# Start-up loads reordered, and attention's gate matmuls in 64-column pairs, in a streaming-encoder block

## The diff under test

The first five weight slots are no longer issued in one go: the x of half 1 is issued after the third slot's load, slots four and five read the last piece of that x, and the tables and the next x come after them. In attention each 128-column gate matmul becomes two of 64 columns that write the two halves of the output partitions, and the pieces are dealt differently: d(k) issues k pieces. In w_out, the scalings of half 0 begin two steps later.

```diff
 (load_first_a1: the two table loads move out of it)
+        def load_tables():
             P.op("sp", dma_fn(biasT[:].rearrange("p h q -> p (h q)"), btd), reads=[B_ring[4]], writes=[B_bias], dma="bia")
             P.op("sp", dma_fn(cct[:], ccd), writes=[B_cc], dma="ccs")
+            load_xp(512, "xpa")
...
-                P.op("pool", dma_fn(ring[:, i, 0:n], wst[:, o:o + n]), writes=[B_ring[i]], dma=f"ring{i}")
+                extra = [B_x[6][1]] if 4 <= nslot[0] <= RING_SLOTS else []
+                P.op("pool", dma_fn(ring[:, i, 0:n], wst[:, o:o + n]), reads=extra, writes=[B_ring[i]], dma=f"ring{i}")
...
-        def by_two(s, one, then=None):
+        def by_two(s, one, then=None, wait=0):
...
-                spread.extend(items)
+                spread.extend([lambda: None] * wait + items)
...
-        def spread_xs(s, gcol):
-            by_two(s, lambda kc: norm_apply(xs_ap(kc, s), B_x[kc][s], hs_ap(kc, s), B_h[kc][s], kc, s, gcol))
+        def spread_xs(s, gcol, wait=0):
+            by_two(s, lambda kc: norm_apply(xs_ap(kc, s), B_x[kc][s], hs_ap(kc, s), B_h[kc][s], kc, s, gcol), None, wait)
...
-            first = [(jp, load_slot(f"GU{f}_{jp}")) for jp in range(head if len(subs) > 1 else 0)]
+            first = []
+            for jp in range(head if len(subs) > 1 else 0):
+                if jp == 3 and loaded is not None:
+                    loaded()
+                first.append((jp, load_slot(f"GU{f}_{jp}")))
             if loaded is not None:
-                loaded()
+                load_tables()
...
                             for kc in range(lo, lo + 2):
-                                w0 = (m % 4) * 1024 + kc * 128
-                                ins = t.matmul(bank_ap(b), ring[:, sl[0], w0:w0 + 128], hs[:, kc, cols],
-                                               start=(kc == 0), stop=(kc == 7))
+                                for e in range(2):
+                                    w0 = (m % 4) * 1024 + kc * 128 + 64 * e
+                                    ins = t.matmul(ps[64 * e:64 * e + 64, b * 512:(b + 1) * 512],
+                                                   ring[:, sl[0], w0:w0 + 64], hs[:, kc, cols],
+                                                   start=(kc == 0), stop=(kc == 7))
...
                 if not i:
-                    d(2)
+                    d(1)
                 issue_S(i)
                 tick()
                 if i:
                     issue_zero(i - 1)
+                    d(1)
                     issue_PV(i - 2)
-                    d(1)
                     issue_PV(i - 1)
...
-                d(5 if last else 3)
+                d(5 if last else 4)
                 issue_PV(i)
...
-                d(1)
                 issue_PV(i + 2)
...
         def loaded():
             load_first_a1()
-            load_xp(512, "xpa")
...
-            to_h3 = lambda s: spread_xs(s, G3)
+            to_h3 = lambda s: spread_xs(s, G3, 2)
```

## The computation

```python
x = x + 0.5 * swiglu(rmsnorm(x, ffn1_norm), ffn1_w_gate, ffn1_w_up, ffn1_w_down)   # D 1024, D_FF 2816
h = rmsnorm(x, mix_norm)
u = h @ w_in                                   # pool channels | q | k | v, 512 each
y_pool = pool_mixer(u_pool, pool_w, pool_scale) @ w_branch_pool
y_attn = chunk_attention(q, k, v, rel_bias) @ w_branch_attn   # 8 heads of 64, chunk 64, own + 8 previous
gates = sigmoid(h @ w_gate + b_gate)           # (B, S, 2, D)
merged = gates[:, :, 0] * y_pool + gates[:, :, 1] * y_attn
x = x + merged @ w_out
x = x + 0.5 * swiglu(rmsnorm(x, ffn2_norm), ffn2_w_gate, ffn2_w_up, ffn2_w_down)
out = rmsnorm(x, final_norm)
```

## Baseline

| what | before |
|---|---|
| median of 3 runs | 1546.6 us |
| profiled execution, its own time | 1545.97 us |
| span of the slowest core in it | 1544.4 us |
| TensorE busy | 1492.5 us (97%), 7342 matmuls |
| VectorE / ScalarE busy | 557.2 us (36%) / 454.4 us (29%) |
| L865, gate pieces in attention | 256 matmuls, 68.4 us busy |
| L951, PV | 512 matmuls of 128 x 64 weights |
| TensorE waits, L429 for ScalarE's squares | 20.8 us, 7 times, longest 7.7 us |
| TensorE waits, L384 for VectorE's scalings | 7.0 us, 8 times, longest 3.8 us |
| TensorE waits, L951 for the division (L966) | 6.4 us, 12 times |
| granted TensorE clock, 45 to 60 us and 60 to 75 us | 0.77 and 0.91 of full |

### Its profile

How to read it: one execution, slowest core, us unless ns; L and a number is a source line. 1 busy time by engine, 2 the same in 40 slices (tenths; PEclk the granted TensorE clock), 3 DMA queues, 4 the chain that set the end, 5 groups by cost and what they waited for, 6 DMA issues and landing times.

```text
span 1544.4 us, 20165 instructions; the slowest of 8 cores (1539.2 to 1544.4 us)
## 1 busy us (share of the span) xinstructions
PE 1492.5 (97%) x7342; PEld 664.4 (43%) x7342; DVE 557.2 (36%) x912; ACT 454.4 (29%) x676; POOL 66.4 (4%) x129
## 2 busy tenths in 40 slices
PE   6799999999999999999999999999999999999997
PEld 2244444444443344444444444444433344444444
DVE  2223234312365565323245311224455464221124
ACT  3312211211337733312222311111356634111112
POOL 0000000000000000000000000000000000000000
PEclk9899999999999999999999999999999999999999
DMA  9673245999741243643264993345421433433323
GB/s 167 167 130 62 47 76 91 181 178 154 129 76 28 56 77 60 136 79 59 48 130 81 174 222 63 55 75 92 76 56 28 77 68 76 75 69 58 62 52 109
DMA packets 32480, 142.85 MB, mean 92 GB/s; under 512 B 2816, under 2 KB 5248, under 8 KB 21888
## 3 DMA queue, kind: packets, MB, share of 16 engines
q0 software_dynamic: 18000, 115.09, 43.0%
q1 hardware_dynamic: 14384, 26.48, 5.6%
HBM read 248.25 MB, written 8.39 MB: 166 GB/s over the span
## 4 chain that ended last, share of the span: by engine, by line
PE 89%; DVE 3%; DMA 3%; issue 2%; ACT 2%; DVEq 0%; SPq 0%; POOL 0%; ACTq 0%; POOLq 0%
PE ps L396 77%; PE ps L384 5%; PE ps L951 3%; DMA xs<-xT 2%; PE ps L865 2%; PE ps L913 1%; DMA ring<-wst 1%; DVE ps L921 1%; DVE hs L501 1%; PE ps L452 1%; PE ps L429 0%; DVE areg L966 0%; ACT L495 0%; DVE xs L649 0%; ACT rtmp L495 0%
## 5 line engine op out<-in xcount | busy, mean ns | idle before, releaser
L396 PE MATMUL ps<-hs,ring 128*128 128x512 bf16 x3672 | 807.4, 380 | 0.4 <-DMA ring<-wst 0.4
L396 PEld LDWEIGHTS ps<-hs,ring 128*128 128x128 bf16 x3672 | 360.5, 98 | 437.6 <-issue 8.4
L396 PE MATMUL ps<-areg,ring 128*128 128x512 bf16 (+1 forms) x2004 | 435.3, 372 | 4.0 <-ACT areg L837 4.0
L581 DVE TENSOR_TENSOR areg<-ftmp,ps 128x512 bf16<-128x512 f32 x198 | 135.8, 687 | 527.7 <-PE ps L396 494.5
L396 PEld LDWEIGHTS ps<-areg,ring 128*128 128x128 bf16 x2004 | 195.7, 98 | 225.2 <-issue 7.6
L579 ACT ACTIVATE ftmp<-ps 128x512 f32<-128x512 f32 x198 | 118.2, 597 | 511.9 <-PE ps L396 498.3
L318 POOL DMA_DIRECT2D ring<-wst x125 | 66.2, 531 | 1417.7 <-PE ps L396 1109.0
L595 DVE SCALAR_TENSOR_TENSOR xs<-ps,xs 128x512 f32<-128x512 f32 x69 | 47.6, 690 | 165.6 <-PE ps L396 139.3
L441 ACT ACTIVATE sqt<-xs 128x512 bf16<-128x512 f32 x56 | 35.3, 630 | 217.1 <-DVE xs L595 217.1
L501 DVE SCALAR_TENSOR_TENSOR hs<-xs,cvt,rtmp 128x512 bf16<-128x512 f32 x80 | 54.6, 746 | 44.4 <-ACT rtmp L497 44.4
L921 DVE TENSOR_TENSOR ps<-ps,biasT 128x512 f32<-128x512 f32 (+1 forms) x80 | 47.1, 590 | 60.0 <-PE ps L913 60.0
(11 more groups left out here) (85 smaller groups left out, 621.3 us busy)
## 6 DMA issues: line engine op xcount, KB each, us to landing
ring<-wst POOLq DMA_DIRECT2D x81, 1024.0 KB, 9.5
ring<-wst POOLq DMA_DIRECT2D x40, 704.0 KB, 7.5
xs<-xT SPq DMA_DIRECT2D x3, 2048.0 KB, 25.2
outT<-xs SPq DMA_DIRECT2D x12, 512.0 KB, 22.5
areg<-xT SPq DMA_DIRECT2D x3, 1536.0 KB, 12.0
xs<-xT SPq DMA_DIRECT2D x8, 512.0 KB, 14.4
outT<-xs SPq DMA_DIRECT2D x8, 256.0 KB, 2.2
ring<-wst POOLq DMA_DIRECT2D x2, 512.0 KB, 9.9
```

Of the source, the lines that this page charges most:

```text
L396: ins = t.matmul(out_ap, l, r, start=(i == 0), stop=(i == n - 1))
L581: P.op("dve", (lambda e, bu=bu, ti=ti, j=j: e.tensor_tensor(out=a_ap(j, s), in0=ftmp[:, ti, :], in1=bank_ap(bu), op=ALU.mult)), reads=[B_t ...
```

## Timing with the edit

Run time went down by 0.85%.

The changed kernel takes 1532.6 us (median of 4 runs, 1532.18 to 1533.62) beside 1546.6 us for the kernel before: 14 us less by the medians. The ratio is 0.9915, 95% interval 0.9899 to 0.9931, which is 13 us. In some executions the cores of one die run at a lower clock and the time is longer; these are left out of every ratio here, though a few medians of the experiments contain one. The same core was the slowest in both profiles, so its trace can be laid beside itself: 1544.4 us before, 1531.1 us after.

A forecast was written before the change was run, and what follows sets the result against it. The prediction took the kernel as bound by TensorE, busy for 97% of the span. With 6 us off at the start, net 7 us in attention and nothing in w_out, 1546.6 - 13 = 1533.6 us, called 1534, range 1527 to 1542.

The forecast's parts named there:

- 6 us forecast for the start: Start of the kernel: x landing earlier, slot four's matmuls starting sooner and no scaling wait, together 6 us off.
- attention: forecast 7 us off: Attention: fewer changes of matmul shape and less waiting for the division, against a chain too long; net 7 us off.
- the 0.52 us wait for the division: Attention: this wait should shrink, as four pieces instead of three precede the division; no separate saving given.
- Five changes of shape fewer per group: Attention: five of 15 changes per group go, about 0.11 us each: 0.55 us, in 16 groups 8.8 us.
- a chain of bias, exponential and zeroing that gets too long: Attention: fewer pieces between the last scores and their PV make this chain too long, by about 0.5 us a group.
- the way to slower that the forecast named: Gate matmuls in attention: 64-column pairs run one after the other, adding 54 us, ending near 1590 us; slower 0.05.
- the later scalings in w_out move nothing on the path: w_out: beginning the scalings later was claimed to change nothing on the path; no gain was counted.
- start 2 to 3 us sooner: Start: slot four lands near 49 us; its matmuls still wait some 6 us but start 2 to 3 us sooner.
- the scaling of the second half no longer makes TensorE wait: Start, near 70 us: TensorE's gaps and cold clock at the second half's scaling go, about 4 us.

## Looking back

### Why the total was right and its parts were not

13 to 14 us were measured and 13 us forecast, but only one of the forecast's terms held, attention's. The rest was luck: 6 us forecast for the start didn't come, and 3.4 us in w_out and 2.65 us of clock, neither of them forecast, came in their place.

**Main cause, attention: forecast 7 us off, measured 6.7 us by stages (3.5 us in the first tile, 3.2 us in the second without the clock's part).** With all of attention undone in the changed kernel, its stage, from the first scores to the last logarithm of the sums, went back to 75.2 us a tile from 71.6 and 71.9 us, and the ratio to the kernel before from 0.9915 to 0.9979. Two things act. With only the 64-column pairs the stage took 72.7 us in the first tile: a gate piece in front of PV takes 0.45 us instead of 0.53 us from start to start, a PV in front of a gate piece 0.46 us instead of 0.56 us, and a piece in front of scores gains nothing, so it is the change of shape between them that cost. With only the new deal of the pieces the stage took 72.9 us: the 0.52 us wait for the division is gone, because four pieces instead of three stand ahead of the first PV of a group and because the division starts 0.25 us earlier; two changes of shape fewer a group are in this figure too.

The net was right and the sizes inside it were off. Five changes of shape fewer per group were put at 0.55 us, 8.8 us in all; the pairs alone gave 0.33 us in a group in the middle of the stage and 4.5 us in all, since a change measured about 0.08 us and not 0.11, and one of the five was hidden behind the wait for the division. All 6.4 us of that wait went. The forecast's loss, a chain of bias, exponential and zeroing that gets too long, was of the right kind: put at 0.5 us a group, 8 us in all, it comes to about 4.2 us by an estimate (4.5 and 6.4 less 6.7), of which the trace shows 2.8 us as scores waiting for exponentials; the rest wasn't traced.

The Trainium skill, "TensorEngine Tiling (Array Packing)", section "Tiling Modes", states that changing the tiling mode drains TensorE, and that tiles of one mode work independently. The trace agrees with both, by 0.08 us less per gate piece where the change of shape is gone, and by 512 half matmuls that were busy 67.1 us where 256 full ones took 68.4 us. So the way to slower that the forecast named, half matmuls one after another, did not happen.

**w_out: forecast nothing, measured 3.4 us.** The step that failed is "the later scalings in w_out move nothing on the path". No reason was given with it. The table of before has TensorE's waits for squares as one total, 20.8 us in 7 waits; the first 80 us have 17.8 us of it in 5 waits, and the other two, 1.5 us each, were in w_out. The first scaling stood in front of the next residual add and waited 3.67 us for the root; the add started only behind it, and the square and TensorE's matmul with ones followed the add. With the scalings at once again, the 1.52 us of idle TensorE were back, and w_out's second half took 15.33 us instead of 13.6 us in both tiles.

**The start: forecast 6 us, measured next to nothing.** The slowest core gained 0.67 us up to the second half's first matmuls and kept 0.25 us of it up to attention. With the loads as before and all else changed, the ratio was 0.9921 beside 0.9917 for the change on the same chip: 0.6 us, with intervals of about 2 us on either. Two steps failed. First, slot four's matmuls were to "start 2 to 3 us sooner": they started at 50.17 us, against 51.63 us before, since the slot took 10.9 us from its issue at 39.1 us where the forecast left about 9. The clock took half of these 1.46 us back: it stood at 0.89 of full over 20 to 80 us after and at 0.91 before, and the first 16 of these matmuls took 5.96 us instead of 5.17. Second, and larger, "the scaling of the second half no longer makes TensorE wait", put at about 4 us with the cold clock near 70 us. x was in 15 us sooner, but the last two squares wait for TensorE's matmuls with ones, which stand behind half of slot four's matmuls: they start at 56.6 us after and 57.3 us before. The scalings follow from there, and TensorE waits 3.0 us for those of the second half where it waited 2.7 us; the clock over 70 to 78 us is 0.79 of full in both. Half of the cores did gain, and the metric doesn't see it: in the trace of the change, slot four lands in each pair of neighbours (0 and 1, 2 and 3, and so on) at 45 to 46 us in one core and at 49.5 to 50 us in the other, and the time is that of the slowest core.

**The clock: not forecast, 2.65 us of the slowest core's 13.3 us.** In the trace before, the granted clock fell to its lower level (1.2 of 2.4 GHz) for 3.4 or 6.8 us at the end of the second tile's attention in five of eight cores. TensorE had just idled 1.24, 0.20 and 0.56 us there, for ScalarE's pooled outputs. In the changed kernel it idles 1.21, 0.20 and 0.56 us at the same place, and the clock stayed. With the scalings of w_out at once again it fell there in six cores and in another at the end of the first tile, with attention undone in two cores at the end of the first tile, and with only the loads as before in one core at that place. What decides this isn't settled by these runs, so these 2.65 us are not to be put down to a part of the change.

### What to carry to other kernels

Book each wait to the stage in which it stands before pricing a change: a list over a whole span adds up waits of different causes under one name. Here filler matmuls in the shape of their neighbour were cheaper, and where they were placed was worth about as much as their shape; test the two apart, since their gains overlap. A load brought forward helps only as far as the instructions that use it are issued earlier, and only if the core that is last gets it earlier.

### What was not expected of the hardware

Slots four and five, 1 MB each in the ring, were issued together at 39.1 us with x already in and the next load not issued before 55.6 us. They took until 50.0 us (slot four) and 55.5 us (slot five) on the slowest core; before, the queue's mean of the first 60 us was 6.7 us a slot; on its neighbour, issued at 36.9 us, slot four landed at 45.1 us. The faster and the slower core of every pair differ by 3.7 to 4.9 us in slot four here, and by 1.8 to 3.0 us in the landing of slot five in the kernel before; why isn't shown by any run.

The end of a run of 64-column matmuls in front of scores costs a little more than that of full ones: two pieces and the change behind them take 0.99 us (463.82 to 464.81 us with the pairs alone) instead of 0.96 us (464.54 to 465.50 us before).
